# Eight sample rows projected in TensorE's four column groups, and attention's loads issued in order of use between the first stores

## The diff under test

It has two parts. In the first stage the samples are no longer a seventeenth tile: their 8 rows are loaded into all 128 rows of x, 16 times over, and the seven blocks are projected in two rounds, each into one bank, where block i of a round uses columns 32i to 32i+31 of TensorE and lands in rows 32i to 32i+31. What is left of tile 15 is written out around these rounds, and ScalarE takes in turn the exponentials of f, q and gate, attention's k, the squares and the guess of tile 15, and attention's q and v and the recurrence's v. The three sigmoids of the samples (f, q, gate) become one operation over 96 rows, and the three transposed sample rows become one store. In the attention stage the queries and keys are loaded in six pieces, all head pairs at once, each of the first four values has its own semaphore, and the last three pieces with their values are issued ahead of the stores of units 0, 2 and 4. Cut to its core:

```diff
         def turns(eng, body):
...
-            body(TILES, 0, past=2, more=False)
+        ROUNDS = ((ZF, ZQ, ZG, ZK), (ZV, ZA, ZW))
+        def of_group(g):
+            i = [i for r in ROUNDS for i, x in enumerate(r) if x == g][0]
+            return slice(GROUP * i, GROUP * (i + 1))
...
 # SyncE, after the tiles
+            sp.dma_start(x[:], A["x_sample"][:, 0, :].unsqueeze(0).broadcast_to([P // NS, NS, D])).then_inc(x_loaded, 16)
+            copy_cache(TILES - 1, P - 1)
+            for j in range(TILES - 2, TILES):
+                store_tile(j)
+                store_hgrn(j)
...
+            sp.wait_ge(sample_gate_ready, 1)
             sp.wait_ge(av_ready, TILES + 1)
             sp.wait_ge(v_ready, TILES + 1)
+            for c, src in ((SG, q_nat[of_sample(ZG), :]), (SV, v_nat[of_sample(ZV), 0]), (SAV, av[of_sample(ZW), :])):
+                sp.dma_start(S["sample"][:, c * 512:(c + 1) * 512], src).then_inc(state_stored, 16)
+            sp.wait_ge(cols_ready, 3)
+            sp.dma_start(S["sample_cols"], cols[:]).then_inc(state_stored, 16)
             sp.wait_ge(rotated, 2 * TILES + 2)
+            for c, src in ((SAQ, qk[of_sample(ZA), 0:ATW]), (SAK, qk[of_sample(ZK), ATW:])):
                 sp.dma_start(S["sample"][:, c * 512:(c + 1) * 512], src).then_inc(state_stored, 16)
...
 # TensorE, after the tiles
+            def sample_terms(r, terms):
+                for t in terms:
+                    for g in ROUNDS[r]:
+                        last = nc.tensor.matmul(z_ps[r][of_group(g), :], xT[:, 0, t, of_group(g)],
+                                                w_in[:, t, Z_COLUMN[g]:Z_COLUMN[g] + 512], start=(t == 0), stop=(t == KT - 1),
+                                                tile_position=(0, of_group(g).start))
...
+            j, v = TILES - 1, 1
+            pe.wait_ge(xT_ready, 2 * TILES + 2)
+            pe.wait_ge(av_ready, TILES)
+            sample_terms(0, range(KT))
+            product(j, 3)
+            pe.wait_ge(gate_ready, TILES)
+            sample_terms(1, range(KT // 2))
+            output(j, v, 2)
+            output(j, v, 3)
+            update(j, v)
+            sample_terms(1, range(KT // 2, KT))
+            pe.wait_ge(sample_q_ready, 1)
+            transposes(0, [sig_f[:, h * P:(h + 1) * P] for h in range(HGH)], f_turned)
+            pe.wait_ge(hn_ready, TILES)
+            transposes(2, [hn[:, h * P:(h + 1) * P] for h in range(HGH)], hn_turned)
...
 # VectorE, after the tiles
+                dve.wait_ge(attn_ready, HGH * j + 2)
+                scores(j, 2)
+                silu_gate(j, v)
+                scores(j, 3)
...
+                nc.vector.tensor_scalar(sig_f[three, :], exp_z[three, :], 1.0, None, ALU.add).then_inc(f_steps, 1)
...
+                nc.vector.reciprocal(sig_f[three, :], sig_f[three, :]).then_inc(f_steps, 1)
+                output_mean(j)
...
+                nc.vector.scalar_tensor_tensor(sig_f[of_q, :], z_ps[0][of_q, :], rstd[of_q, 0:1], sig_f[of_q, :], ALU.mult, ALU.mult)\
+                  .then_inc(sample_q_ready, 1)
...
+                new_state(j, v)
+                output_end(j)
...
+                    last = nc.vector.tensor_scalar(cols[:, 2, h, :], t_ps[0][:, h, 0:NS], one_less_lower[:, h:h + 1],
+                                                   lower[:, h:h + 1], ALU.mult, ALU.add)
...
+                hn_drain(j, 2)
+                rope(TILES)
...
 # attention
-        QK_FROM = [0, P, 512, 1024, 1536, SEQ]
+        QK_FROM = [0, P, 2 * P, 512, 1024, 1536, SEQ]
...
-                for c in range(PAIRS if b else 1):
-                    of = slice(c, c + 1) if b else slice(0, PAIRS)
-                    sp.dma_start(qT[:, of, t], S["attqT"][of, :, t].rearrange("c p t -> p c t")).then_inc(qk_in[b], 16)
-                    sp.dma_start(kT[:, of, t], S["attkT"][of, :, t].rearrange("c p t -> p c t")).then_inc(qk_in[b], 16)
+                sp.dma_start(qT[:, :, t], S["attqT"][:, :, t].rearrange("c p t -> p c t")).then_inc(qk_in[b], 16)
+                sp.dma_start(kT[:, :, t], S["attkT"][:, :, t].rearrange("c p t -> p c t")).then_inc(qk_in[b], 16)
...
             load_v(0)
             load_qk(1)
-            for x in range(1, 4):
-                load_v(x)
-            for b in range(2, 5):
-                load_qk(b)
-                for x in range(4 * b - 4, 4 * b):
-                    load_v(x)
+            load_v(1)
+            load_qk(2)
+            load_v(2)
+            load_v(3)
             for k in range(NU):
+                if k in (0, 2, 4):
+                    load_qk(3 + k // 2)
+                    for x in range(4 + 2 * k, 8 + 2 * k):
+                        load_v(x)
                 store(k)
```

More of the change, by code:

```diff
@@ L156, in project_and_hgrn @@
         ones = sb("ones1", [P, 1])
+        cols = sb("cols1", [P, 3, HGH, NS])
         hn = sb("hn", [P, HGW])
@@ L194, in project_and_hgrn @@
                              "o_rstd_ready"))
+        sample_q_ready, sample_gate_ready, cols_ready = (sem(n + "1") for n in ("sample_q_ready", "sample_gate_ready", "cols_ready"))
         SPANS = 7
@@ L216, in turns @@
         def turns(eng, body):
-            body(0, 0, past=0, more=True)
-            body(1, 1, past=1, more=True)
+            body(0, 0, past=0)
+            body(1, 1, past=1)
             with eng.Fori(0, (TILES - 2) // 2) as i:
                 for u in range(2):
-                    body(2 * i + 2 + u, u, past=2, more=True)
-            body(TILES, 0, past=2, more=False)
+                    body(2 * i + 2 + u, u, past=2)
+        ROUNDS = ((ZF, ZQ, ZG, ZK), (ZV, ZA, ZW))
+        def of_group(g):
+            i = [i for r in ROUNDS for i, x in enumerate(r) if x == g][0]
+            return slice(GROUP * i, GROUP * (i + 1))
         block = ctx.enter_context(nc.Block())
@@ L260, in store_tile, with copy_cache, body @@
                   .then_inc(akT_stored, 16)
-            def body(n, u, past, more):
+            def copy_cache(j, rows):
+                for name in ("k", "v"):
+                    src = A["cache_attn_" + name][0].rearrange("b w h e -> b w (h e)")
+                    sp.dma_start(A[f"new_{name}_sample"][:, bass.ds(j * P, rows), :], src[:, bass.ds(j * P + 1, rows), :])\
+                      .then_inc(cache_stored, 16)
+            def body(n, u, past):
                 if past:
@@ L266, in body @@
                     sp.wait_ge(squares_done, n)
[L267 to L270, removed]
+                sp.dma_start(x[:], A["x_prompt"][0, bass.ds(n * P, P), :]).then_inc(x_loaded, 16)
                 if past == 0:
@@ L278, in body @@
                 if past:
[L280 to L284, removed]
+                    copy_cache(n - 1, P)
                 if past == 2:
@@ L289, in _, with of_sample @@
             turns(sp, body)
-            store_tile(TILES - 1)
-            store_hgrn(TILES - 1)
+            sp.wait_ge(xT_filled, 2 * TILES)
+            sp.wait_ge(squares_done, TILES)
+            sp.dma_start(x[:], A["x_sample"][:, 0, :].unsqueeze(0).broadcast_to([P // NS, NS, D])).then_inc(x_loaded, 16)
[3 more added lines that the diff above has]
+                store_hgrn(j)
             sp.wait_ge(state_ready, HGH * TILES)
             sp.dma_start(A["new_hgrn_prompt"].rearrange("h k v -> k h v"), state[:]).then_inc(state_stored, 16)
[L296 to L300, removed]
+            def of_sample(g):
+                return slice(of_group(g).start, of_group(g).start + NS)
+            sp.wait_ge(sample_gate_ready, 1)
             sp.wait_ge(av_ready, TILES + 1)
             sp.wait_ge(v_ready, TILES + 1)
+            for c, src in ((SG, q_nat[of_sample(ZG), :]), (SV, v_nat[of_sample(ZV), 0]), (SAV, av[of_sample(ZW), :])):
+                sp.dma_start(S["sample"][:, c * 512:(c + 1) * 512], src).then_inc(state_stored, 16)
+            sp.wait_ge(cols_ready, 3)
+            sp.dma_start(S["sample_cols"], cols[:]).then_inc(state_stored, 16)
             sp.wait_ge(rotated, 2 * TILES + 2)
-            sp.wait_ge(gate_ready, TILES + 1)
-            for c, src in ((SV, v_nat[0:NS, 0]), (SAQ, qk[0:NS, 0:ATW]), (SAK, qk[0:NS, ATW:]), (SAV, av[0:NS, :]),
-                           (SG, gate[0:NS, :])):
+            for c, src in ((SAQ, qk[of_sample(ZA), 0:ATW]), (SAK, qk[of_sample(ZK), ATW:])):
                 sp.dma_start(S["sample"][:, c * 512:(c + 1) * 512], src).then_inc(state_stored, 16)
-            sp.wait_ge(state_stored, 16 * 9)
+            sp.wait_ge(state_stored, 16 * 7)
             sp.wait_ge(cache_stored, 32 * TILES)
@@ L350, in output, with update, body @@
                                  start=False, stop=True).then_inc(o_done, 1)
-            def body(n, u, past, more):
+            def update(j, v):
+                pe.wait_ge(k_after_ready, j + 1)
+                pe.wait_ge(akT_ready, j + 1)
+                for h in range(HGH):
+                    last = nc.tensor.matmul(t_ps[1][:, h, :], k_after[:, h * HGD:(h + 1) * HGD],
```

(172 more changed lines are left out.)

## The program it belongs to

```python
D_MODEL, SEQ, DEC_BATCH = 1024, 2048, 8
HG_HEADS, HG_HEAD_DIM, ATT_HEADS, ATT_HEAD_DIM = 4, 128, 8, 64
DILATED_PATTERNS = ((128, 1), (512, 4), (2048, 16))      # (window, dilation)

def mixer_inputs(h, w_in_l, lb_l, pos):                  # h: normalised rows; w_in_l: 1024 x 3584
    z = h @ w_in_l
    zq, zf, zi, zg, aq, ak, av = jnp.split(z, cuts, axis=-1)          # 512 columns each
    f = lb_l + (1.0 - lb_l) * jax.nn.sigmoid(zf)
    return silu(zq), 1.0 - f, zi, log(f), zg, rope_partial(aq, pos), rope_partial(ak, pos), av

# recurrence: S_t = diag(f_t) S_{t-1} + (1 - f_t) v_t^T,  o_t = S_t^T q_t
hq, hk, hv, hlf, zg, aq, ak, av = mixer_inputs(rmsnorm(xp, ...), ...)      # prompt
hg_o, s_fin = hgrn2_recurrence(hq, hk, hv, hlf, s0)
res = [dilated_attention_prompt(aq, ak, av, w, d) for w, d in DILATED_PATTERNS]
xp = xp + mixer_output(hg_o, zg, merge_dilations(...), ...)           # norm, silu gate, w_out
xp = xp + channel_mixer(rmsnorm(xp, ...), ...)                        # 64 experts, 2 per row
# the sample rows: the same, with state_hgrn and the caches as the past
```

## The kernel as it stood

| What | us |
|---|---|
| Time before, median of three | 3021.01 |
| The profiled execution: its own time / its span | 3025.56 / 3023.7 |
| TensorE / VectorE / ScalarE busy | 2781.7 / 1986.0 / 836.7 |
| Granted TensorE clock, 985 to 1040 / 1040 to 1085 / 1085 to 1120 us | 1.00 / 0.77 / 0.67 |
| VectorE: sum, reciprocal and product of one sigmoid gate (128x512) | 0.41 + 3.35 + 0.75 |
| VectorE: masking and sum of one head's scores | 1.22 + 1.91 |
| VectorE: new state / scaling and gating of the output / its drain | 1.11 / 0.69 + 0.69 / 0.69 |
| VectorE: rotary products and sums of a tile | 0.88 + 0.29 + 0.28 |
| ScalarE: a table load, of which the guess of 1/sqrt needs two | 1.28 |
| First store of finished attention rows issued at | 1102.42 |

### One profiled run, no edit

How to read it: one execution, slowest core, us unless ns; L and a number is a source line. 1 busy time by engine, 2 the same in 40 slices (tenths; PEclk the granted TensorE clock), 3 DMA queues, 4 the chain that set the end, 5 groups by cost and what they waited for, 6 DMA issues and landing times. The chain is left out here.

```text
span 3023.7 us, 47892 instructions
## 1 busy us (share of the span) xinstructions
PE 2781.7 (92%) x17669; PEld 1488.3 (49%) x17669; DVE 1986.0 (66%) x4070; ACT 836.7 (28%) x1768; POOL 376.2 (12%) x532
## 2 busy tenths in 40 slices
PE   8999999999999879997799959999999999999950
PEld 4555555555555468885454524444444444444420
DVE  5776677667776446666787647656566565665649
ACT  2222222222222136563533311221222212222122
POOL 1121112111121001532000000000000000000023
PEclk9999999999999979998899969999999999999985
DMA  8322332233222173755655528999999999999968
GB/s 303 128 81 88 129 101 80 80 125 112 82 80 80 27 194 108 224 168 177 220 179 178 225 94 343 413 408 410 416 408 414 411 412 410 413 411 411 407 242 353
DMA packets 192903, 721.51 MB, mean 239 GB/s; under 512 B 64792, under 2 KB 100648, under 8 KB 167216
## 3 DMA queue, kind: packets, MB, share of 16 engines
q1 hardware_dynamic: 161792, 609.70, 52.8%
q0 software_dynamic: 23568, 85.34, 8.4%
q10 hardware_dynamic: 7456, 25.37, 2.3%
HBM read 615.99 MB, written 171.47 MB: 260 GB/s over the span
## 5 line engine op out<-in xcount | busy, mean ns | idle before, releaser
L364 PE MATMUL z_ps<-w_in,xT 128*128 128x512 f32 x1904 | 838.4, 593 | 2.4 <-DMA w_in<-in_w_in_dram 2.4
L364 PEld LDWEIGHTS z_ps<-w_in,xT 128*128 128x128 f32 x1904 | 353.6, 191 | 403.8 <-issue 403.8
L1950 PE MATMUL a_ps<-w_gate,xT 128*64 128x512 f32 x1024 | 456.1, 598 | 3.4 <-DVE hidden L2050 2.8
L1950 PE MATMUL a_ps<-w_up,xT 128*64 128x512 f32 x1024 | 456.2, 599 | 0.0
L2034 DVE COPY hiddenT<-h_ps 128x384 f32<-128x384 f32 x64 | 35.7, 557 | 377.3 <-PE h_ps L1968 377.3
L1950 PEld LDWEIGHTS a_ps<-w_gate,xT 128*64 128x64 f32 x1024 | 135.7, 137 | 286.9 <-issue 285.9
L1325 PE MATMUL o_ps<-w_out,catT 128*128 128x512 f32 x544 | 249.6, 613 | 6.8 <-DVE catT L1696 5.9
L1978 PE MATMUL ya_ps<-w_down,hiddenT 128*64 128x512 f32 x1024 | 235.4, 602 | 1.3 <-ACT y L1907 1.3
L1959 PE MATMUL b_ps<-w_up,xT 128*32 128x256 f32 x2048 | 233.4, 381 | 0.0
L1959 PE MATMUL b_ps<-w_gate,xT 128*32 128x256 f32 x2048 | 233.4, 380 | 0.0
L2046 DVE RECIPROCAL sig_a<-sig_a 64x512 f32<-64x512 f32 x64 | 214.1, 3345 | 2.2
(11 more groups left out here) (356 smaller groups left out, 4093.5 us busy)
## 6 DMA issues: line engine op xcount, KB each, us to landing
w_gate<-in_w_expert_gate_dram SPq DMA_DIRECT2D x64, 2048.0 KB, 9.1
w_up<-in_w_expert_up_dram SPq DMA_DIRECT2D x64, 2048.0 KB, 15.2
w_down<-in_w_expert_down_dram SPq DMA_DIRECT2D x64, 2048.0 KB, 16.0
scratch_y_slots<-y ACTq DMA_DIRECT2D x64, 384.0 KB, 10.4
scratch_y_slots<-blank POOLq DMA_DIRECT2D x6, 2688.0 KB, 15.0
w_in<-in_w_in_dram SPq DMA_DIRECT2D x7, 2048.0 KB, 17.9
scratch_att<-att_rows SPq DMA_DIRECT2D x48, 264.0 KB, 2.2
parts<-scratch_att SPq DMA_DIRECT2D x16, 792.0 KB, 6.2
```

Source lines behind the costliest of these rows:

```text
L364: last = nc.tensor.matmul(z_ps[(u + g) % 2][:], xT[:, u, t, :], w_in[:, t, Z_COLUMN[g]:Z_COLUMN[g] + 512], start=(t == 0), stop=(t == KT - 1))
L1950: last = nc.tensor.matmul(a_ps[k * WIDE:(k + 1) * WIDE, :], xT[:, u, c, 0:WIDE], w[:, u, c, :], start=(c == 0), stop=(c == KT - 1))
```

## Timing with the edit

The edit saved 1.6% of the run time.

The kernel after the change takes 2971.7 us, the median of four runs (2969.02 to 2977.41), against 3021.15 us before (four runs too): a ratio of 0.9836, 95% interval 0.9819 to 0.9853. The prediction was 2967 us.

What follows compares the result with a forecast made beforehand. The prediction took TensorE to bound the projection up to the attention stage. It summed 3021.0 - 32 (projection) - 22 (store) - 2.5 (keys) + 2.5 (clock) = 2967 us, range 2955 to 2983.

Steps and rivals of the forecast that it cites:

- Four blocks in the time of one: Projection of the samples on TensorE: column groups run side by side, two rounds of about 7 us, 14 in place of 49.
- VectorE's chain sets the new end of the projection: End of projection: VectorE's exposed last-tile chain ends at about 1018 in place of 1050.6, stores add perhaps 1; gain about 32 us.
- The store behind the loads: Attention: SyncE issues the first store after about half the early loads, not behind all; the 22 us lost are gained.
- smaller second load of keys: Attention, wait before the second scores: a smaller second key load saves some 2.5 us more.
- the reserve for the clock: Gappy tail of the projection: a lower TensorE clock may take back a few us, 2.5 in the sum.
- the base: Whole kernel: the time before the change from which the forecast gains were taken off, 3021.0 us.

## Afterwards

### Why the prediction was right in its sum, and where it was off

**The main cause.** The change saves 49.5 us by the medians, and for two separate reasons. The samples' seven blocks run side by side in TensorE's columns: 14.3 us in place of about 49. With the blocks kept apart by waits they took 50.4 us, and attention began at 1059.13 us, where it had begun before the change (1059.42; after it, 1025.57). And the stores of attention's first finished rows leave SyncE before the last loads: with all loads put ahead of the stores again, VectorE waited 14.05 us for a store, and four steps of attention took 34.6 us in place of 15.5. The projection half alone ran at 0.9874 of the time before (0.9855 to 0.9894), the attention half alone at 0.9923 (0.9905 to 0.9941), the whole at 0.9836 (0.9819 to 0.9853). The halves were timed beside 3028.15 us for the kernel before, the whole beside 3021.15, and the medians of the halves make some 61 us together; that they add up is shown in the traces, where the copy that ends these steps of attention came 34.8 us earlier with the projection half, 25.1 with the attention half and 59.0 with both.

**Four blocks in the time of one: right.** The prediction had seen four column groups side by side in the experts' products and expected 14 us for the samples' seven blocks; 7.07 + 3.63 + 3.63 were measured. The Trainium skill, "TensorE: Matmul & The Clock Gate", section "Measured speedup vs the span model", gives 2.38 times for three column tiles. The traces are above that, and they decide here: the three blocks of the second round took 10.98 us for each half of their terms when they were kept apart, waits included, and 3.63 side by side, 3.0 times; the four of the first round took 28.39 and 7.07, 4.0 times.

**VectorE's chain sets the new end of the projection: right, with other members.** The prediction added up VectorE's operations behind the last tile's score that follows the first round, some 17 us from 1001, and 1 us of stores, for a gain of 32 us. The chain ran without a pause from 1001.80 to 1016.6, 14.8 us, and attention began 33.85 us earlier. The gate that the sum counts behind this score ran ahead of it (995.63 to 1000.21); small operations that the sum has no row for took part of its place, among them one more product of 0.75 us and 1.2 us for the samples' columns. So that the end came within 2 us is in part luck. TensorE is only just behind this chain: with the blocks issued one after another they took 22.5 us longer and attention began 20.4 us later; with waits between them as well they took 36.0 us longer and it began 33.6 us later, so VectorE's chain covers some 2 us of it. What the merged sigmoid is worth was not run by itself: three in place of one would add two sums and two reciprocals to this chain, an estimate of 7.5 us by their times before (0.41 + 3.35).

**The store behind the loads: right in place and size.** The prediction took the full 22 us that four steps of attention had lost to VectorE's wait for the first store as gained, and 2.5 us for the smaller second load of keys. Measured with the attention half alone: 25.1 us at the copy behind these steps (1105.66 in place of 1130.72), of which the shorter wait for the second keys gave 3 (1.09 us in place of 4.12). The Trainium skill, "DMA: Bandwidth & Descriptors", section "Queues, rings and completion order", says that on each DMA engine descriptors are consumed in the order of their ring. No run here tests that order: what held the store back came ahead of it, in the order of issue on SyncE (issued at 1102.42, and at 1041.54 after the change), and VectorE went on 4 us after that issue.

**What was off: the reserve for the clock, and the base.** The prediction kept 2.5 us back for a lower clock of TensorE in the gaps at the end of the projection. None was needed there: the granted clock is 1.00 from 992 to 1012 us, where all of the projection's last products run but one group of transposes (1013.66). The clock cost its time elsewhere, in attention behind later waits, 2.3 us from trace to trace; that the two sizes are alike is luck. And the sum took rows of an execution of 3025.56 us off a median of 3021.01. The traces differ by 56.5 us, the medians by 49.5; 4.4 us of the 7 are that the execution traced before was slower than its median, and 2.7 that the one traced after was faster. Trace against trace the forecast gain of 54 us was 2.5 too small, and against the medians it was 4.5 too large: that gap is why 2967 was some 5 us low. Which steps of the untraced runs differ was not seen.

### What to carry to other kernels

A small batch that sits at the end of a long row of big tiles should not be treated as one more tile: put its blocks of weights into different column groups, and put the group loop inside the loop over terms, since the order alone decided 20 of the 34 us here. In a stage that begins with many loads, look at where the first store that frees a buffer stands in the issuing engine's order; loads that are needed later belong behind it. A wait in a stage bound by TensorE can cost more than its length: behind the wait of 15 us the granted clock was 0.50, and the next steps took 6 us more.

### What the runs showed of the hardware that was not expected

**A wait costs the clock too.** Windows of the kernel before show it; after the length come busy times, then the granted clock (PEclk), the share of DMA, and GB/s. The first stretch lies right behind the 15 us in which TensorE stood still for the store.

```profile
1109.00:1122.00 13.00, 13.00 (x58) 11.51 (x60) 4.98 (x20) 4.80 (x12) 0.00 (x0) 0.50 0.16 43
1127.00:1227.00 100.00, 100.00 (x837) 86.30 (x836) 67.20 (x269) 60.01 (x134) 18.72 (x26) 1.00 0.44 124
```

At 0.50, the lower level of 1.2 GHz, a step of attention takes up to 7.32 us (the copies at 1114.38 and 1121.70) in place of 3.87, since TensorE is busy throughout. So of the loss of 22 us about 16 us were the step with the wait and 6 us the three slow steps behind it.

**The same wait does not always cost the same.** Halfway through attention TensorE waits for a copy of GpSimd in every one of these traces: 3.84 us before, 3.91 after, 3.98 with the attention half alone. The step with this wait takes 7.2 to 7.5 us more than 3.87 in all of them. With the attention half alone the two steps behind it lost another 3.45 and 1.15 us; before the change one lost 0.59, and after it none did.

```profile
1210.34 2.08 PE L916 MATMUL s_ps<-kc,qc 64*128 64x128 f32 x16 [3.98 <-POOL qc L885]
```

```profile
1217.00:1225.00 8.00, 8.00 (x38) 6.51 (x36) 3.19 (x11) 2.30 (x5) 0.00 (x0) 0.50 0.35 132
```

Both views are of the attention half alone: the wait, and the clock behind it. Later TensorE waits in each of them for a copy of VectorE: 3.46 us before, 3.52 after, 3.35 with the attention half alone. The steps around this wait took 3.3 us more with the attention half alone than before, and 3.0 us more after the whole change. Together with the first wait this makes up the 7.5 us by which the attention half's gain shrank from 25.1 us at its first steps to 17.5 behind attention, and the 2.3 us that the whole change gave back. It may be where single runs of one kernel differ by several us; that was not traced.

**Blocks in order still overlap.** Products of one block that follow each other in the same 32 columns started 0.43 us apart, but at the edge to a block in other columns two or three started together: 22.59 us for four blocks, 28.39 with waits between them, 7.07 term by term.
